# First modulation of a transformer block: computed by pairs of k-tiles, with three column chunks of w_in streamed beside it

### Which function is being tuned?

```python
mod = jax.nn.silu(c) @ w_ada[l] + b_ada[l]          # w_ada: 2048 x 12288
shift1, scale1, gate1, shift2, scale2, gate2 = jnp.split(mod, N_MOD, axis=-1)
h = rms_norm(x, norm1_w[l]) * (1.0 + scale1[:, None]) + shift1[:, None]
proj = h @ w_in[l]                                  # w_in: 2048 x 8192
...
x = x + gate1[:, None] * (merged @ w_o[l])
h2 = rms_norm(x, norm2_w[l]) * (1.0 + scale2[:, None]) + shift2[:, None]
f = jnp.square(jax.nn.relu(h2 @ w_ff1[l])) @ w_ff2[l]
x = x + gate2[:, None] * f
```

### What was edited?

The first modulation is computed for two k-tiles of the activation at a time: eight steps, each over 256 columns of shift1 and the same 256 of scale1 (4 MB in four buffers of 1 MB, `first`). VectorE takes three of four k-tiles of w_ada and TensorE the fourth, as columns at once; GpSimd takes none. When a step is done, its two k-tiles of the activation are modulated and multiplied by those of the first three chunks of w_in, which are loaded interleaved with the steps and accumulate in three pairs of PSUM banks. The remaining parts of `mod` come in 16 pieces of 512 columns, 256 tiles of 256 KB as before in count and size, each one k-tile of 512 columns where it was two of 256; `TILES_IN` says how many fall in each chunk, none before chunk 3.

```diff
-AC = 256
-AK = 2
+AC = CH
 ADA_RING = 4
-PRO = 2 * D // CH * (KT // UK)
+EARLY = 3
+FIRST_RING = 4
...
     w_in = t["w_in"][0]
-    for i in range(2):
-        add(("in", 4 * i), w_in, 0, CH * i, KT, 0)
-        add(("in", 4 * i + 1), w_in, 0, 3 * POOL_W + CH * i, KT, 1)
-        add(("in", 4 * i + 2), w_in, 0, POOL_W + CH * i, KT, 0)
-        add(("in", 4 * i + 3), w_in, 0, 2 * POOL_W + CH * i, KT, 1)
+    cols = [CH * i + part * POOL_W for i in range(2) for part in (0, 3, 1, 2)]
+    early = [define(("in", n), w_in, 0, cols[n], KT, n) for n in range(EARLY)]
+    for i in range(KT // UK):
+        for c in early:
+            take_unit(c, i)
+        for sub in range(2):
+            for c in early:
+                take_half(c, c.units[i], sub)
+    for n in range(EARLY, 8):
+        add(("in", n), w_in, 0, cols[n], KT, n % 2)
     for n in range(4):
...
-PIECES = ([(("in", n), 2 * D + AC * n) for n in range(8)]
-          + [(("ga", n), 3 * D + AC * n) for n in range(4)]
-          + [((("gb", "ub")[j], n), 3 * D + AC * (4 + 2 * n + j)) for n in range(4) for j in range(2)]
-          + [(("wo", n), 3 * D + AC * (12 + n)) for n in range(4)]
-          + [(("f1", i, 2 * j), 5 * D + AC * (2 * i + j)) for i in range(4) for j in range(2)])
-PIECE_OF = {name: p for p, (name, _) in enumerate(PIECES)}
+PIECES = [2 * D + AC * p for p in range(12)] + [5 * D + AC * p for p in range(4)]
+ROWS = (0, 1, 2, 3, 12, 13, 14, 15)
+TILES_IN = {**{("in", n): m for n, m in zip(range(EARLY, 8), (10, 10, 16, 14, 14))},
+            **{("ga", n): 6 for n in range(4)}, **{("ua", n): 3 for n in range(4)},
+            **{("gb", n): 11 for n in range(4)}, **{("ub", n): 5 for n in range(4)},
+            **{("wo", n): 9 for n in range(2)}, ("wo", 2): 10,
+            **{("f1", 0, n): 4 for n in range(1, 4)}, **{("f2", i, n): 4 for i in range(2) for n in range(4)},
+            **{("f1", 1, n): 4 for n in range(4)}, ("f1", 2, 0): 4}
...
     banks = ctx.enter_context(nc.psum_tensor("banks", [P, 8, CH], F32))
-    pair = [banks[:, 0:2, :], banks[:, 2:4, :]]
+    pair = [banks[:, 0:2, :], banks[:, 2:4, :], banks[:, 4:6, :]]
...
-    ada_w = sb("ada_w", [P, ADA_RING, AK, AC], 167360)
+    ada_w = sb("ada_w", [P, ADA_RING, AC], 167360)
...
+    first = [sb(f"ada_first{u}", [P, UK, 2, SEQ], at_) for u, at_ in enumerate((204768, 212960, 221152, 167360))]
+    def sum_cols(i):
+        return banks[:, 6 + i % 2, 0:4]
...
     def sync_program(S):
+        first_w = t["w_ada"][0].rearrange("(k p) (m n) -> p k m n", p=P, n=D)
+        def first_load(i, u):
+            if i > 0:
+                S.wait_ge(*of("first_pe", (i - 1, u)))
+                S.wait_ge(*of("first_vec", (i - 1, u, 2)))
+            for m_ in range(2):
+                S.dma_start(first[u][:, :, m_, :], first_w[:, u * UK:(u + 1) * UK, m_, i * SEQ:(i + 1) * SEQ]).then_inc(*landed(f"first_landed{u}", i))
...
+        for i in range(KT // 2):
+            for u in range(FIRST_RING):
+                if i % 2 == 0 and u == (2 if i else FIRST_RING):
+                    for n in range(EARLY):
+                        unit_load(i // 2 * EARLY + n)
+                first_load(i, u)
+            if i == 0:
+                for n in range(EARLY):
+                    unit_load(n)
+        for u in range(EARLY * (KT // UK), len(UNITS)):
+            unit_load(u)
...
-        def ada_load(p, q):
-            u = p * (KT // AK) + q
+        def ada_load(u):
+            if u >= KT * len(PIECES):
+                return
             if u >= ADA_RING:
-                v = u - ADA_RING
-                G.wait_ge(*of("ada_acc", (v // (KT // AK), v % (KT // AK) * AK + AK - 1)))
-            col = PIECES[p][1]
-            G.dma_start(ada_w[:, u % ADA_RING, :, :], t["w_ada"][0, q * AK * P:(q + 1) * AK * P, col:col + AC]
-                        .rearrange("(k p) n -> p k n", p=P)).then_inc(*landed(f"ada_landed{u % ADA_RING}", u))
+                G.wait_ge(*of("ada_acc", u - ADA_RING))
+            col, q = PIECES[u // KT], u % KT
+            G.dma_start(ada_w[:, u % ADA_RING, :],
+                        t["w_ada"][0, q * P:(q + 1) * P, col:col + AC]).then_inc(*landed(f"ada_landed{u % ADA_RING}", u))
...
-        for w in range(PRO):
-            col, u = w // 4, w % 4
-            n, k = col % 2, u * UK
-            r = raw[:, w % RAW, :, :]
-            G.wait_ge(*of(f"raw_landed{w % RAW}", ("ada", w)))
...
+        def first_pe(i, u):
+            T.wait_ge(*of(f"first_landed{u}", i))
+            if u == 0 and i >= 2:
+                T.wait_ge(*of("mod1_sum", i - 2))
+            if u == 0 and i == 1:
+                T.wait_ge(*of("cols_made"))
+            for j in range(4):
+                mm = T.matmul(sum_cols(i)[:, j:j + 1], first[u][:, UK - 1, j // 2, j % 2 * P:(j % 2 + 1) * P],
+                              cT[:, (u + 1) * UK - 1:(u + 1) * UK], start=(u == 0 and j == 0), stop=False)
+            mm.then_inc(*done("first_pe", (i, u)))
+        def first_sum(i):
+            T.wait_ge(*of("first_vec", (i, FIRST_RING - 1, 2)))
+            for j in range(4):
+                mm = T.matmul(sum_cols(i)[:, j:j + 1], acc_v[:, i % 2, j * P:(j + 1) * P], ones[:, 0:1],
+                              start=False, stop=(j == 3))
+            mm.then_inc(*done("first_summed", i))
...
+        for i in range(KT // 2):
+            more = i + 1 < KT // 2
+            for n in range(EARLY):
+                if more:
+                    first_pe(i + 1, n)
+                if n == 0:
+                    T.wait_ge(*of("a_low", ("in", i)))
+                if i == 0 and n == 2:
+                    T.wait_ge(*emptied[0])
+                    T.wait_ge(*emptied[1])
+                for k in (2 * i, 2 * i + 1):
+                    mm_tile(C["in", n], k, STAT["in"])
+            if more:
+                first_pe(i + 1, FIRST_RING - 1)
+                first_sum(i + 1)
...
+        def ada_tiles(c, k):
+            for u in TILES[c.name, k]:
+                p, a = u // KT, u % KT
+                acc_, w, c_ = ada_acc[p % 2][:, :], ada_w[:, u % ADA_RING, :], cT[:, a:a + 1]
                 V.wait_ge(*of(f"ada_landed{u % ADA_RING}", u))
-            if a == 0:
-                if p >= 2:
-                    V.wait_ge(*of("ada_summed", p - 2))
-                V.tensor_scalar(acc_, w, c, None, ALU.mult).then_inc(*done("ada_acc", (p, a)))
+                if a == 0:
+                    if p >= 2:
+                        V.wait_ge(*of("ada_summed", p - 2))
+                    V.tensor_scalar(acc_, w, c_, None, ALU.mult).then_inc(*done("ada_acc", u))
+                else:
+                    V.wait_ge(*of("ada_acc", u - 1))
+                    V.scalar_tensor_tensor(out=acc_, in0=w, scalar=c_, in1=acc_, op0=ALU.mult, op1=ALU.add).then_inc(*done("ada_acc", u))
...
+        def first_vec(i, u):
+            acc_ = acc_v[:, i % 2, :]
+            V.wait_ge(*of(f"first_landed{u}", i))
+            for kk in range(UK - 1):
+                w, c_ = first[u][:, kk, :, :].rearrange("p m n -> p (m n)"), cT[:, u * UK + kk:u * UK + kk + 1]
+                if (u, kk) == (0, 0):
+                    if i == 0:
+                        V.wait_ge(*of("cT_made"))
+                    if i >= 2:
+                        V.wait_ge(*of("first_summed", i - 2))
+                    V.tensor_scalar(acc_, w, c_, None, ALU.mult).then_inc(*done("first_vec", (i, u, kk)))
+                else:
+                    V.wait_ge(*of("first_vec", (i, u, kk - 1) if kk else (i, u - 1, UK - 2)))
+                    V.scalar_tensor_tensor(out=acc_, in0=w, scalar=c_, in1=acc_, op0=ALU.mult,
+                                           op1=ALU.add).then_inc(*done("first_vec", (i, u, kk)))
...
+        def first_mod(i):
+            ks = slice(2 * i, 2 * i + 2)
+            V.wait_ge(*of("first_summed", i))
+            V.tensor_tensor(mod1[:, :, ks], sum_cols(i).rearrange("p (m k) -> p m k", m=2), bias1[:, :, ks],
+                            ALU.add).then_inc(*done("mod1_sum", i))
+            V.wait_ge(*of("mod1_sum", i))
+            V.tensor_tensor(mod1[:, 1, ks], mod1[:, 1, ks], norm1[:, ks], ALU.mult).then_inc(*done("mod1_made", i))
...
+        for i in range(KT // 2):
+            more = i + 1 < KT // 2
+            for n in range(EARLY):
+                if more:
+                    first_vec(i + 1, n)
+                if n == 0:
+                    modulate("in", 2 * i, tmp0)
+                    if i == 0:
+                        for h in range(AHEAD):
+                            rest(h)
+                rest(EARLY * i + n + AHEAD)
+            if more:
+                first_vec(i + 1, FIRST_RING - 1)
+                first_mod(i + 1)
```

More of the change, by code:

```diff
@@ L104, in __init__, with take_unit, take_half, define @@
         self.k0, self.first, self.last = k0, k0 == 0, k0 + nk == whole
-        self.half, self.unit, self.pair, self.width, self.before = half, unit, pair, width, before
+        self.pair, self.width, self.before = pair, width, before
```

(194 more changed lines are left out.)

255 lines of the change are left out of this document (85 added, 170 removed).

### Where does the old version spend its time?

The page is one execution under the profiler, slowest core; times in us unless marked ns, Lnnn a source line. Parts: engine busy times, 40 slices in busy tenths (PEclk is TensorE's granted clock), DMA queues, the critical chain, the costliest instruction groups (busy, mean ns, idle before and its releaser), DMA issues.

```text
span 2374.9 us, 27301 instructions
## 1 busy us (share of the span) xinstructions
PE 2247.7 (95%) x10579; PEld 1802.9 (76%) x10579; DVE 1527.1 (64%) x2050; ACT 1082.4 (46%) x1566; POOL 297.0 (13%) x374
## 2 busy tenths in 40 slices
PE   5689999999898999999999998999999999999998
PEld 1267878877687888888888887788887787777786
DVE  6878778879877655655655655555655435666664
ACT  1054445643335543443443444555554624555543
POOL 6733221123322100100100100000000000000000
PEclk9899999999999999999999999999999989999999
DMA  9887856678877756756756755444445543333333
GB/s 337 306 278 268 281 176 220 208 230 294 272 246 245 235 192 197 245 191 199 246 189 200 237 179 176 142 152 150 142 142 195 175 144 125 107 107 107 107 124 124
DMA packets 225268, 468.52 MB, mean 197 GB/s; under 512 B 13850, under 2 KB 19188, under 8 KB 224500
## 3 DMA queue, kind: packets, MB, share of 16 engines
q1 hardware_dynamic: 196944, 388.78, 49.4%
q0 software_dynamic: 20480, 67.13, 8.6%
q10 hardware_dynamic: 7716, 10.88, 1.3%
HBM read 464.65 MB, written 2.10 MB: 197 GB/s over the span
## 4 chain that ended last, share of the span: by engine, by line
PE 86%; DVE 7%; DMA 3%; ACT 2%; issue 2%; POOL 0%; ACTq 0%; DVEq 0%; SPq 0%
PE banks L571 25%; PE banks L573 24%; PE banks L572 24%; PE banks L582 2%; DVE ada_acc_vec L1560 2%; PE banks L832 2%; DMA ada_w<-in_w_ada 1%; PE banks L844 1%; DVE ada_acc L1513 1%; DMA raw<-in_w_ada 1%; PE banks L858 1%; PE banks L859 1%; PE banks L857 1%; PE banks L908 1%; ACT w_high L1036 0%
## 5 line engine op out<-in xcount | busy, mean ns | idle before, releaser
L1492 DVE TENSOR_TENSOR w_low<-raw,w_high 128x1024 fp32r<-128x1024 f32 x674 | 821.7, 1224 | 600.9 <-ACT w_high L1036 599.6
L1036 ACT CAST w_high<-raw 128x1024 fp32r<-128x1024 f32 x674 | 701.3, 1047 | 806.0 <-PE banks L573 805.2
L571 PE MATMUL banks<-w_high,act_a_high 128*128 128x512 f32 (+1 forms) x1696 | 689.4, 406 | 17.8 <-DVE w_low L1492 8.4
L573 PE MATMUL banks<-w_high,act_a_low 128*128 128x512 f32 (+1 forms) x1696 | 668.0, 394 | 0.0
L572 PE MATMUL banks<-w_low,act_a_high 128*128 128x512 f32 (+1 forms) x1696 | 667.1, 393 | 0.0
L571 PEld LDWEIGHTS banks<-w_high,act_a_high 128*128 128x128 f32 x1696 | 326.5, 193 | 97.6 <-issue 27.3
L573 PEld LDWEIGHTS banks<-w_high,act_a_low 128*128 128x128 f32 x1696 | 325.8, 192 | 69.5
L572 PEld LDWEIGHTS banks<-w_low,act_a_high 128*128 128x128 f32 x1696 | 326.8, 193 | 61.6
L438 POOL DMA_DIRECT2D ada_w<-in_w_ada x256 | 186.6, 729 | 949.8 <-DVE ada_acc L1513 943.6
L571 PE MATMUL banks<-w_high,act_b_high 128*128 128x512 f32 x640 | 250.8, 392 | 0.8 <-DVE act_b_low L1717 0.8
L573 PE MATMUL banks<-w_high,act_b_low 128*128 128x512 f32 x640 | 250.0, 391 | 0.0
(11 more groups left out here) (336 smaller groups left out, 2198.3 us busy)
## 6 DMA issues: line engine op xcount, KB each, us to landing
raw<-in_w_ff SPq DMA_DIRECT2D x128, 1024.0 KB, 5.2
raw<-in_w_in SPq DMA_DIRECT2D x64, 1024.0 KB, 6.5
ada_w<-in_w_ada POOLq DMA_DIRECT2D x256, 256.0 KB, 5.0
raw<-in_b_w_in SPq DMA_DIRECT2D x44, 1024.0 KB, 5.0
raw<-in_a_w_in SPq DMA_DIRECT2D x36, 1024.0 KB, 5.1
raw<-in_w_ada SPq DMA_DIRECT2D x32, 1024.0 KB, 7.4
raw<-in_w_o SPq DMA_DIRECT2D x16, 1024.0 KB, 7.8
raw<-in_a_w_out SPq DMA_DIRECT2D x16, 1024.0 KB, 5.1
```

What stands on the lines that cost most here:

```text
L571: T.matmul(out, xh, wh, start=(c.first and k == 0), stop=False)
L573: last = T.matmul(out, xl, wh, start=False, stop=(c.last and k == c.nk - 1))
L1036: A.copy(WH[:, h % SPL, :, :], split_ap(h)).then_inc(*done("high", h))
L1492: V.tensor_tensor(WL[:, h % SPL, :, :], split_ap(h), WH[:, h % SPL, :, :].bitcast(F32), ALU.subtract).then_inc(*done("low", h))
```

### How long did it take before?

| | before |
|---|---|
| time, median of 3 | 2381.77 us (2379.18 to 2386.35) |
| profiled execution | 2376.18 us, span 2374.9 us |
| mean granted TensorE clock | 0.974 |
| busy: PE, DVE, ACT, POOL | 95%, 64%, 46%, 13% |
| chain that ended last: PE, DVE, DMA, ACT | 86%, 7%, 3%, 2% |
| matmul L571, chunks with act_a | 1696 of 406 ns (pipelined) |
| rest of a half unit, DVE L1492 | 674 of 1224 ns |
| k-tile of 256 columns, DVE L1513 | 480 of 483 ns |
| k-tile of 512 columns in the first modulation, DVE L1560 | 56 of 1333 ns |

### Did it help?

| | before | after |
|---|---|---|
| time, median | 2381.59 us (4 runs, 2379.18 to 2386.35) | 2358.89 us (4 runs, 2357.20 to 2362.68) |
| profiled execution | 2376.18 us, span 2374.9 us | 2358.21 us, span 2357.0 us |
| norm after chunk 2, start of VectorE's sum | 202.5 us | 169.1 us |
| norm after chunk 7, start of VectorE's sum | 316.4 us | 309.2 us |
| between the two | 113.9 us | 140.1 us |

What follows compares the result with a forecast made beforehand. The prediction took w_ada loads to bound the opening and VectorE, with the tile ring alike, chunks 3 to 7. It summed 42 - 14 + 3 = 31 us faster, giving 2350 us, range 2328 to 2374.

Steps and rivals of the forecast that it cites:

- main cause: Before chunk 0: TensorE waits for the first modulation until 129.70 us; the change puts three chunks, 62 us of matmuls, into the wait.
- Step 1: Opening, first three chunks of w_in: loads take 152 us, the end some 10 us; done at about 160 us, 42 us earlier.
- way to slower: Interleaved opening: each step's round through the engines stalls in-order queues; three chunks end near 185 us, 2390 us; slower 0.05.
- VectorE's step: Opening: free of GpSimd, VectorE's 512-wide step takes 0.76 us; its work totals 121 us, under the loads.
- Step 2: Chunks 3 to 7: VectorE needs 126 us against 112 us before, so 14 us of the gain return.
- the ring of tiles: Chunks 3 to 7: four tiles per round of about 6.5 us, 1.6 us a tile against 1.3 us a k-tile.
- Step 3: Chunks after chunk 7: fewer VectorE steps gain about 3 us.

### Why the prediction held, and which of its steps missed

The forecast was 31 us faster, 2350 us; measured were 22.7 us, 2358.89 us, inside the range. The way and the main cause were right. The first gain was too large by 8.6 us, the loss behind it too small by 12 us and argued from limits that were not the ones measured, and the last gain was near in size by an argument that the runs don't bear out. The traces place 12.0 us of gain in the part that was changed, well under the 31 of the forecast, so that the measured time came as near as it did is in part luck.

- **The main cause.** Before, TensorE's first matmul on w_in waited 129.7 us for the first modulation. Now the 288 matmuls of three chunks run beside that work, from 39.3 us on, while the loads of w_ada and w_in pass at 348 GB/s, and the norm after chunk 2 starts at 169.1 instead of 202.5 us: 33.4 us won. Of these 26.2 were given back in chunks 3 to 7, which take 140.1 us from norm to norm instead of 113.9.
- **Step 1, "three chunks are done at about 160 us, 42 us earlier": too large by 8.6 us.** The forecast let the loads set the pace to 152 us, added some 10 us and wrote 160; its own sum is 162. What follows the last buffer took 15.3 us: 5.2 us for sum, modulation and low part, one after the other on three engines, and 10 us instead of 7.7 for the last 36 matmuls, the first of which run 0.43 us apart at a granted clock of 0.72 after TensorE's wait. The 152 us themselves came out, 152.75, but by luck. The loads of w_ada had landed by 147 us, and from 90 us on no engine waited for one. What repeats is a round of 17.0 us for each of the eight steps of two k-tiles, in which TensorE waits 2.1 us for the low part of the activations, which VectorE makes: the round through the engines that the forecast had named only as its way to slower. No run separates that round from the loads, which for the 5.8 MB of a step need 16.7 us at the 345 GB/s of 60 to 140 us, an estimate. The Trainium skill, "DMA: Bandwidth & Descriptors", section "Bandwidth", has 341 GB/s for a transfer of 1 MB issued by GpSimd; the 348 GB/s of loads of 0.5 and 1 MB issued by SyncE here are near it.
- **VectorE's step.** The forecast took 0.76 us for a 512-wide step once GpSimd has no share of the sum; the trace has 751 ns after and 1333 ns before. In the kernel before, seven steps from 76.5 us on, while GpSimd stood idle, took 0.76 us each, and those beside GpSimd's work 1.35 to 1.65 us. That agrees with the Trainium skill, "Perfetto Trace Analysis", section "Optimizing Scalar/DVE Operations": the two engines share a read port of the memory, so moving work between them may not help.
- **Step 2, "14 us return": they were 26.** The forecast took its 14 us from one limit, 126 us of VectorE's work against 112 us before, and gave the ring of tiles, 1.6 us a tile against 1.3 us of a k-tile, no term of its own. Neither size was the one measured. A k-tile lasts 1.4 us, since the 98 records that the forecast divided hold ten small ones, and a chunk took 22.2 to 23.1 us before and not 20.6. VectorE was busy 110 us in these chunks, with four buffers, with eight and without loads; beside the rests and the steps it had 13 us of other work, where the forecast had 27. And 64 tiles at 1.6 us are 102 us, less than the chunks last: on the mean the ring should have cost nothing. Two costs add up in their place. With eight buffers instead of four in these chunks the stretch took 124.9 us and the kernel 2346.11 us: 15 us were the ring, at 1.7 us a tile. Without any load of those tiles the stretch took 124.4 us, so the bandwidth was not the limit. With loads, steps and their sums left out altogether it took 115.0 us and the kernel 2334.43 us: the remaining 10 us go with the 64 steps and the four sums. Of these 8.6 are in chunk 4 (32.9 us without the loads, 24.3 without the tiles), where ten tiles meet the making of the bands, which stood ahead of chunk 3 before, and TensorE stands 6.7 us before the sum of a piece. With 40 instead of 64 tiles in these chunks and the others later the stretch took 122.5 us.
- **Where the 26 us stand.** They lie where TensorE must have a finished piece of the modulation. Its waits for the sums are 11.6 us, the slices with these holes ran at a granted clock of 0.83 to 0.91, and over the five chunks its matmuls took 8.1 us more. Chunk 4 took 35.5 us instead of 23.1 and chunk 7 30.2, while chunk 5 with 16 tiles lost 2.4 us and chunk 6 with 14 none; the last 5 us are VectorE, which came to the norm 6.0 us after the end of chunk 7 instead of 1.2.
- **Step 3, "about 3 us from fewer VectorE steps": 4.8 us in the first block, but hardly for that reason.** The 4.8 us are a balance: the lead of 7.2 us at the norm after chunk 7 fell to 2.0 us at the last matmul on `y_a_low` (493.1 before, 491.1 after), then rose to 10.7 us at the first of w_o and 12.0 us at the block's end. TensorE's wait for the merged activations to be turned went from 10.5 to 3.6 us. With the later tiles again in two steps of 256 columns it stayed at 3.9 us and the first block ended at most 2 us later. Where tiles and sums stand among the chunks is left as the likely cause of that wait; this was not tried alone.
- **What is left.** Between the profiled executions 12.0 us stand at the end of the first block and 17.9 at the end. The other 5.9 arose in the second block, whose program the change leaves alone; kernels with the change took both the shorter and the longer time for it, as the last section shows, so it is not counted as the change's work. The medians differ by 22.7 us. The 4.8 us between that and the spans are there because the profiled execution of the kernel before, 2376.18 us, was faster than all four timed ones (2379.18 to 2386.35 us); where in those four the time lies, no trace shows.

### What carries over to other kernels?

When work is moved into a wait, follow it to the next landmark behind: what was displaced (128 half-wide steps beside eight chunks before, 64 whole ones beside five now, with the bands) sets what is kept. Size a ring by its round: buffers times the time one tile may take must exceed issue, landing beside the other loads, and the step. Here these took 0.28, 4.6 to 7.9 and 0.76 us on the chain, so four buffers allow 1.4 to 2.2 us a tile. Compare chunk by chunk, and look for the place where another engine needs the finished tiles: over five chunks 64 tiles at 1.7 us are 109 us, less than the 114 us that the chunks took before, and still the ring cost 15 us. Here two limits of like length on one queue did not hide in each other: 15 and 10 us of a loss of 26 us. Before the larger alone is taken, look in the trace whether one fills the other's gaps.

### What did the runs show of the hardware that was not expected?

The second block has the same program in all kernels of this study, yet from the end of the first block (last f2 matmul) to the first matmul on `act_d_low` the profiled executions took 773.8 to 780.0 us: 779.8 before the change, 773.9 after it, 773.8 with eight buffers, 773.9 without the loads, 779.5 with the later tiles in half steps, 776.1 without the tiles and 780.0 with the tiles spread. Most of it lies between 1837 and 2254 us of the kernel before; the two stretches, before and then after (length, busy us of PE, PEld, DVE, ACT, POOL with counts, PEclk, DMA share, GB/s):

```profile
1837.00:2254.00 417.00, 402.99 (x2196) 320.74 (x2195) 241.07 (x410) 203.36 (x420) 3.16 (x8) 0.95 0.39 126
```

```profile
1824.00:2236.00 412.00, 397.66 (x2196) 316.63 (x2194) 240.39 (x410) 203.48 (x420) 3.16 (x8) 0.96 0.40 127
```

The counts agree, the clock doesn't quite: 0.95 and 0.96 of full speed. In which stretches the lower clock is granted differs between executions of this same program: of two neighbouring slices of 50 us the kernel before had 0.98 and 0.80 (from 1850 us), the changed kernel at the same place 1.00 and 0.83 (from 1837.5 us). That the clock makes the whole 6 us is not shown. So a difference of 6 us in this kernel needs its landmark in the part that was changed before it is called an effect.
